# In_proj scan states: first two chunks summed in PSUM, and one decay load issued one tap later

## The diff under test

Three things change. (1) The weights of the first chunk's tokens decay to the end of the second chunk (`cs_two`, the sum of two chunk totals, is the bias of their exponential), and the products of the first two chunks accumulate in one half of a PSUM bank; that sum is the first entering state, and VectorE copies it instead of forming it from two halves. (2) The third chunk's state is put in the other half of bank 4, not in bank 3. (3) `load_cs(1)` is issued after `tap0(1, 0)`, not before `b_tokens(0)`.

```diff
--- before.py
+++ after.py
@@ -386,8 +386,8 @@
         pe.wait_ge(k.xtok_done, g * 4 + 4)
         pe.wait_ge(k.cbm_done, g + 1)
         for c in range(3):
-            out = ps[:, 4, c * 256:(c + 1) * 256] if c < 2 else ps[:, 3, 0:256]
-            last = pe.matmul(out, k.btok[:, c, :], k.xdd[:, c, :], start=True, stop=True)
+            half = slice(256, 512) if c == 2 else slice(0, 256)
+            last = pe.matmul(ps[:, 4, half], k.btok[:, c, :], k.xdd[:, c, :], start=(c != 1), stop=(c != 0))
         last.then_inc(k.state_ready, 1)
 
     def ssd_3(g):
@@ -844,11 +844,12 @@
         act.activation(k.dtr[:, :], k.dtl[:, :], ACT.Exp, scale=-1.0).then_inc(k.dt_exp, 1)
 
     def decay_sums():
-        act.wait_ge(k.cs_done, 4)
+        act.wait_ge(k.cs_done, 5)
         act.dma_start(k.d_cs, k.cs[:, :]).then_inc(k.cs_stored, 16)
         for c in range(4):
             t = slice(c * SC, (c + 1) * SC)
-            act.activation(k.dtw[:, t], k.cs[:, t], ACT.Exp, scale=-1.0, bias=k.cs[:, (c + 1) * SC - 1:(c + 1) * SC]).then_inc(k.dt_exp, 1)
+            bias = k.cs[:, (c + 1) * SC - 1:(c + 1) * SC] if c else k.cs_two[:, :]
+            act.activation(k.dtw[:, t], k.cs[:, t], ACT.Exp, scale=-1.0, bias=bias).then_inc(k.dt_exp, 1)
 
     def load_cs(g):
         if g >= 2:
@@ -941,9 +942,9 @@
             decay_sums()
             act.wait_ge(k.cs_stored, 16)
             load_cs(0)
-            load_cs(1)
             b_tokens(0)
             tap0(1, 0)
+            load_cs(1)
             tap0(1, 1)
             high(2, 0)
             exps(0)
@@ -1284,6 +1285,8 @@
             t = slice(c * SC, (c + 1) * SC)
             dve.tensor_tensor_scan(out=k.cs[:, t], data0=k.ones[0:NH, :], data1=k.dta[:, t], initial=0.0,
                                    op0=ALU.mult, op1=ALU.add).then_inc(k.cs_done, 1)
+        dve.wait_ge(k.cs_done, 4)
+        dve.tensor_tensor(k.cs_two[:, :], k.cs[:, SC - 1:SC], k.cs[:, 2 * SC - 1:2 * SC], ALU.add).then_inc(k.cs_done, 1)
 
     def dt_columns():
         dve.wait_ge(k.dt_exp, 7)
@@ -1329,17 +1332,11 @@
         dve.wait_ge(k.e_done, g * 3 + 3)
         if g:
             dve.wait_ge(k.yoff_ready, g)
-        for c in (1, 2):
-            w = k.dec[g % 2][:, :, c - 1:c].to_broadcast([P, HG, 64])
-            before = ps[:, 4, 0:256] if c == 1 else k.hst[:, 0, :]
-            own.link(dve.tensor_tensor(k.htmp[:, :].rearrange("p (h d) -> p h d", h=HG),
-                                       before.rearrange("p (h d) -> p h d", h=HG), w, ALU.mult))
-            added = ps[:, 4, 256:512] if c == 1 else ps[:, 3, 0:256]
-            ins = dve.tensor_tensor(k.hst[:, c - 1, :], k.htmp[:, :], added, ALU.add)
-            if c == 1:
-                own.link(ins)
-            else:
-                ins.then_inc(k.state_done, 1)
+        w = k.dec[g % 2][:, :, 1:2].to_broadcast([P, HG, 64])
+        own.done(dve.tensor_copy(k.hst[:, 0, :], ps[:, 4, 0:256]))
+        own.link(dve.tensor_tensor(k.htmp[:, :].rearrange("p (h d) -> p h d", h=HG),
+                                   ps[:, 4, 0:256].rearrange("p (h d) -> p h d", h=HG), w, ALU.mult))
+        dve.tensor_tensor(k.hst[:, 1, :], k.htmp[:, :], ps[:, 4, 256:512], ALU.add).then_inc(k.state_done, 1)
 
     def ssd_4(g):
         dve.wait_ge(k.ydiag_ready, g + 1)
@@ -1753,7 +1750,7 @@
                 with ExitStack() as s3:
                     k.wdt = sb(s3, "wdt", [P, KT * NH])
                     k.wdt_hi, k.wdt_lo = (sb(s3, x, [P, KT * NH], F32R) for x in ("wdt_hi", "wdt_lo"))
-                    k.acc = sb(s3, "acc", [P, SEQ])
+                    k.acc, k.cs_two = sb(s3, "acc", [P, SEQ]), sb(s3, "cs_two", [NH, 1])
                     k.dtx, k.dta, k.dte, k.dtu, k.dt_, k.dtr, k.cs, k.dtmask = (
                         sb(s3, x, [NH, SEQ]) for x in ("dtx", "dta", "dte", "dtu", "dt_", "dtr", "cs", "dtmask"))
                     k.dtl, k.dtw = k.acc[0:NH, :], k.dtu
```

## The computation

```python
da_cs = jnp.cumsum(dt * a.reshape(G, J), axis=2)
xdt = x * dt[..., None]
...
y_diag = jnp.einsum('bclsg,bclsgj,bcsgjp->bclgjp', cb, lmat, xdt)
decay_to_end = jnp.exp(da_cs[:, :, -1:] - da_cs)
states = jnp.einsum('bclgn,bclgj,bclgjp->bcgjpn', bm, decay_to_end, xdt)
chunk_decay = jnp.exp(da_cs[:, :, -1])

def step(h, inp):
    st, dec = inp
    return dec[..., None, None] * h + st, h
...
y_off = jnp.einsum('bclgn,bclgj,bcgjpn->bclgjp', cm, jnp.exp(da_cs), states_in)
return (y_diag + y_off).reshape(b, L, N_SSM_HEADS, P)
```

## Where the time went without the edit

| what | value |
|---|---|
| time, median of 3 runs | 629.87 us |
| profiled execution: its time | 628.49 us |
| profiled execution: its span | 626.2 us |
| PE busy | 604.7 us (97%) |
| DVE busy | 417.8 us (67%) |
| ACT busy | 338.8 us (54%) |
| chain that ended last | PE 71%; DVE 15%; ACT 8%; issue 5%; DMA 1% |
| granted TensorE clock of the cores | 0.994 to 0.998 |
| `csb<-cs_scratch` loads | 8, median 5.0 us from issue to landing |

### Its profile

One profiled execution on the slowest core, in us unless ns is written; L12 is line 12 of the kernel. 1 busy time (PEld: TensorE's weight loads), 2 busy tenths in 40 slices (PEclk: granted clock), 3 DMA queues, 4 the chain that ended last, 5 costly groups with the idle time before them and its releaser, 6 DMA issues.

```text
span 626.2 us, 10571 instructions; the slowest of 8 cores (624.0 to 626.3 us)
## 1 busy us (share of the span) xinstructions
PE 604.7 (97%) x3963; PEld 508.8 (81%) x3963; DVE 417.8 (67%) x882; ACT 338.8 (54%) x706; POOL 11.6 (2%) x26
## 2 busy tenths in 40 slices
PE   7999799999999999999999999999999999999995
PEld 6798779897979798989999999999999988333341
DVE  4787868686868777575568899999656462134352
ACT  4674773738374755544666666668547251133341
POOL 0000000000000000000020000000003000000000
PEclk9999989999999999999999999999999999999998
DMA  8834343433335351589948576677870944899992
GB/s 240 297 142 132 108 128 97 141 105 131 108 129 129 107 182 54 140 253 335 355 162 261 182 246 219 209 241 246 259 230 18 272 132 141 276 285 329 343 323 68
DMA packets 37803, 121.43 MB, mean 194 GB/s; under 512 B 4408, under 2 KB 8698, under 8 KB 37754
## 3 DMA queue, kind: packets, MB, share of 16 engines
q1 hardware_dynamic: 33482, 116.50, 58.4%
q10 hardware_dynamic: 4272, 4.28, 2.7%
HBM read 120.43 MB, written 0.33 MB: 193 GB/s over the span
## 4 chain that ended last, share of the span: by engine, by line
PE 71%; DVE 15%; ACT 8%; issue 5%; DMA 1%; DVEq 0%; ACTq 0%; SPq 0%
PE ps L305 9%; PE ps L730 9%; PE ps L320 9%; PE ps L299 5%; PE ps L297 5%; PE ps L298 5%; PE ps L321 4%; DVE cv L1517 3%; DVE fwlo L275 3%; PE ps L561 3%; PE ps L754 3%; PE ps L669 2%; PE ps L597 2%; PE ps L590 2%; PE ps L408 1%
## 5 line engine op out<-in xcount | busy, mean ns | idle before, releaser
L297 PE MATMUL ps<-hs,whi 128*128 128x512 f32 x192 | 78.4, 408 | 0.0
L299 PE MATMUL ps<-hs,wlo 128*128 128x512 f32 x192 | 75.6, 394 | 0.0
L298 PE MATMUL ps<-hs,whi 128*128 128x512 f32 x192 | 75.4, 393 | 0.0
L320 PE MATMUL ps<-hs0h,fwhi 128*128 128x388 f32 x232 | 69.0, 366 | 0.6 <-DVE fwlo L275 0.6
L1245 DVE SCALAR_TENSOR_TENSOR cacc<-xbc,par,cacc 128x511 f32<-128x511 f32 (+3 forms) x96 | 63.8, 666 | 6.1 <-ACT cacc L865 3.8
L305 PE MATMUL ps<-hw,raw 128*128 128x194 f32 (+1 forms) x384 | 66.2, 328 | 0.0
L305 PEld LDWEIGHTS ps<-hw,raw 128*128 128x128 f32 x384 | 64.1, 189 | 0.6
L321 PE MATMUL ps<-hs0h,fwlo 128*128 128x194 f32 x232 | 58.5, 252 | 0.0
L275 DVE TENSOR_TENSOR fwlo<-more,fwhi 128x1024 fp32r<-128x1024 f32 x39 | 47.1, 1221 | 16.6 <-ACT fwhi L269 16.6
L320 PE MATMUL ps<-fh,fwhi 128*128 128x384 f32 x176 | 50.8, 361 | 0.8 <-DVE fwlo L275 0.5
L269 ACT ACTIVATE fwhi<-more 128x1024 fp32r<-128x1024 f32 x39 | 41.1, 1053 | 18.8 <-PE ps L321 18.8
(11 more groups left out here) (245 smaller groups left out, 1189.4 us busy)
## 6 DMA issues: line engine op xcount, KB each, us to landing
raw<-in_slabs SPq DMA_DIRECT2D x112, 512.0 KB, 6.3
more<-in_slabs SPq DMA_DIRECT2D x104, 512.0 KB, 7.2
csb<-cs_scratch ACTq DMA_DIRECT2D x8, 514.0 KB, 5.0
h<-in_x SPq DMA_DIRECT2D x8, 256.0 KB, 8.4
par<-in_par SPq DMA_DIRECT2D x1, 306.0 KB, 10.3
rows<-in_rows SPq DMA_DIRECT2D x1, 256.0 KB, 3.7
out<-down SPq DMA_DIRECT2D x2, 128.0 KB, 2.3
wdt<-in_wdt SPq DMA_DIRECT2D x1, 128.0 KB, 4.6
```

Of the source, the lines that this page charges most:

```text
L297: pe.matmul(ps[:, bank, :], wh, k.hs[:, c, 0, :], start=(c == 0), stop=False)
L298: pe.matmul(ps[:, bank, :], wh, k.hs[:, c, 1, :], start=False, stop=False)
L299: return pe.matmul(ps[:, bank, :], wl, k.hs[:, c, 0, :], start=False, stop=(c == KT - 1))
L320: pe.matmul(ps[:, bank, 0:2 * width], k.fwhi[i][:, w], halves, start=start, stop=False, skip_group_check=True)
```

## A guess before measuring

TensorE was taken to bound the kernel in in_proj, with only its waits to win: 2.5 to 2.9 us of 3.0 us, counted as 2.5, so 629.9 - 2.5 = 627.4 us, 8 times in 10 between 626.3 and 629.2 us.

## Measured

Change in run time: -0.46%.

| | before | after |
|---|---|---|
| time, undisturbed runs | 629.71 to 629.87 us | 626.41 and 627.89 us |
| ratio, with its 95% interval | 1 | 0.9954 [0.9938, 0.9971] |
| profiled execution: time, span | 628.49, 626.2 us | 626.41, 624.0 us |
| spans of the 8 cores | 624.0 to 626.3 us | 620.8 to 624.0 us |
| PE busy / DVE busy on core 0 | 602.95 / 417.97 us | 601.16 / 414.01 us |

The change makes the kernel 0.46% faster: 0.0046 times 629.8 us is 2.9 us, with 1.8 to 3.9 us inside the interval. In some executions of both kernels the granted clock of a die falls to about 0.95 and the time rises to 649 us or more; the times and ratios here leave those out.

A forecast was written before the change was run, and what follows sets the result against it.

The forecast's parts named there:

- The bound: In in_proj TensorE is nearly always busy and bounds the kernel; only its waits can be won.
- The length of the new chain: VectorE, chunk states to second entering state: two linked operations behind a copy, about 1.26 us, ending 0.58 us earlier.
- What that is worth: TensorE's off-diagonal products: five of eight groups wait, 3.0 us in total; 2.5 to 2.9 us of it goes.
- The third group, counted as nothing: One of three groups without the TensorE wait: the shorter chain frees VectorE alone there, counted as nothing.
- The discount to 2.5 us: Some gain may be lost where another operation sets TensorE's next wait, so 2.5 us is counted.
- The added addition in the first group: Small dependent VectorE addition ahead of the decays' product: adds 0.1 to 0.3 us, taken up by about 1.0 us slack.
- The later load costs nothing: Second group's load, issued at about 56.2 us while ScalarE waits: issue is free, rows wanted some 9 us later.
- The slower outcome that the prediction named: Later load lands after ScalarE wants it, delaying TensorE's slabs by 2 to 3 us: about 631 us; no chance given.

## Review

### Why the prediction was right, and where its sizes were off

The main cause of the measured gain is the shorter chain on VectorE between the chunk states and the semaphore that releases TensorE's off-diagonal products. It fell from 1.84 to 1.28 us in the fourth group and from 1.85 to 1.25 us in the first, and in the five groups in which TensorE had been waiting for it that time came off TensorE's schedule: the two stretches of TensorE's work that hold those waits became 2.93 us shorter, and the measured gain is 2.9 us (ratio 0.9954, interval 0.9938 to 0.9971). With the state part of the change alone the kernel had a ratio of 0.9959 to the one before.

- **The bound: TensorE, and only its waits can be won.** Right. VectorE's busy time fell by 4.0 us over the kernel, and that by itself is worth nothing: with an unused product of 0.42 us added to each group behind the semaphore, VectorE was busy 417.13 us, near the 417.97 us of the kernel before, and the ratio stayed at 0.9957. With the same product ahead of the semaphore it was 0.9998.
- **The length of the new chain: 1.26 us, ending 0.58 us earlier.** Right: 1.28 us measured, 0.56 us shorter. The estimate rested on how close independent operations start to each other (0.34 us) against linked ones (0.46 us); after the change the copy and the product stand 0.34 us apart. The Trainium skill, "VectorE: DVE Perf Modes", section "Two Vector instructions with no wait between them", says that a held instruction starts only when every earlier Vector instruction has finished. By its rule the product behind the copy is not held, as the inputs and outputs of both start at the same partition. This trace agrees: the copy takes 0.42 us and the product starts 0.34 us after it.
- **What that is worth: five waits of 0.50 to 0.76 us, cut by 0.50 to 0.58 us each, 2.5 to 2.9 us.** Right in its upper part; the lower end rested on a wait that was read too short. The prediction let a wait give no more than the idle time in the row of the products. The first and the eighth group waited 0.76 us there and wait 0.18 and 0.17 us now; the fourth, fifth and sixth waited 0.50, 0.53 and 0.49 us and show no idle time of the products now. That is 2.7 us. But the loads of the products' weights, with which TensorE starts, had stood idle longer: 0.74, 0.77 and 0.74 us in the fourth, fifth and sixth group, and 0.17, 0.18 and 0.17 us now. In the first group, before and after:

```profile
68.39 0.97 PEld L408 LDWEIGHTS ps<-ct,hst 128*128 128x128 f32 x8 [1.00 <-DVE hst L1338]
```

```profile
67.28 0.97 PEld L408 LDWEIGHTS ps<-ct,hst 128*128 128x128 f32 x8 [0.42 <-DVE hst L1339]
```

Over the eight groups the idle time of these loads fell from 4.84 to 1.87 us, by 2.97 us, which is the 2.93 us of the stretches within 0.04 us (a load that waits for nothing shows 0.17 us too). From the first group's transposes to its off-diagonal products the kernel is 0.60 us faster, and the rounds that end at these products of the fourth, fifth, sixth and eighth group are 0.55, 0.58, 0.55 and 0.58 us shorter: nearly the whole 0.56 to 0.60 us of the chain each time. The third group, counted as nothing, gave 0.07 us. (The profile models the ends of products, so the idle time in their rows is the less exact of the two.)

- **The discount to 2.5 us, for a next wait set by another operation.** This is the term that was mis-sized. The waits of the other lines kept their lengths (1.0, 1.0, 0.8, 0.8 and 0.7 us after, 1.0, 1.0, 0.9, 0.8 and 0.7 us before), none took the gain back, and the 2.9 us at the top of the sum came through. The predicted 627.4 us was some 0.5 us above the 626.9 us that the ratio gives (0.9954 times 629.8 us), inside the stated 626.3 to 629.2 us.
- **The added addition in the first group goes into slack.** Right. It takes 0.15 us, and the first exponential starts 0.61 us after the last sum instead of 0.44 us, so the delay is 0.17 us. The rows after:

```profile
50.02 1.36 DVE L1286 TENSOR_TENSOR_SCAN cs<-ones,dta 32x128 f32<-32x128 f32 x4
51.41 0.15 DVE L1289 TENSOR_TENSOR cs_two<-cs 32x1 f32<-32x1 f32 x1
51.99 0.40 ACT L852 ACTIVATE dtu<-cs,cs_two 32x128 f32<-32x128 f32 x1 [3.54 <-DVE cs_two L1289]
...
53.31 0.68 DVE L1294 TENSOR_TENSOR dtu<-dtu,dt_ 32x512 f32<-32x512 f32 x1 [1.75 <-ACT dtu L852]
54.81 0.24 PE L420 MATMUL ps<-ident,dt_ 32*128 32x32 f32 x1
```

The product of the decays ends at 53.99 us and TensorE begins to turn these columns at 54.81 us: 0.82 us of slack are left of 1.01 us.

- **The later load costs nothing.** Right in its effect, wrong in its place. The prediction put the issue at about 56.2 us, behind the tap; the trace has it at 54.69 us, while ScalarE still runs the copy ahead of the tap:

```profile
54.47 0.49 ACT L904 ACTIVATE btok<-ps 128x384 f32<-128x384 f32 x1 [1.19 <-PE ps L375]
54.69 0.37 ACTq L858 DMA_DIRECT2D csb<-cs_scratch  x1
54.85 0.80 ACT L866 ACTIVATE cacc<-xbc,par 128x512 f32<-128x512 f32 x1
```

Before the change the two loads were issued from 53.57 to 54.52 us. With the load moved alone the kernel had a ratio of 0.9999 (0.9988 to 1.001). The landing times show why it is neither good nor bad:

```profile
csb<-cs_scratch ACTq DMA_DIRECT2D x1, 514.0 KB, 6.3
```

```profile
csb<-cs_scratch ACTq DMA_DIRECT2D x1, 514.0 KB, 3.8
...
csb<-cs_scratch ACTq DMA_DIRECT2D x1, 514.0 KB, 8.4
```

These are the DMA issues of single loads: the first group's load before the change (6.3 us from issue to landing), then the first and the second group's after it (3.8 and 8.4 us). On core 0 the first load lands 2.5 us sooner after its issue, but the cores differ by more than that in either kernel: it took 3.5 to 7.1 us on the eight cores before (mean 5.4) and 3.6 to 7.4 us after (mean 5.5), so the missing neighbour did not speed it up. The second lands at 54.69 + 8.4 = 63.1 us and is wanted at 65.12 us. The slower outcome that the prediction named, this load landing later than ScalarE's need, was 2.0 us away on core 0 and 1.4 us on the nearest core.

The load that came close was the first group's. After the change it landed 0.03 us ahead of ScalarE's need on core 1 (3.68 us ahead on core 0). In the kernel with the load moved alone it was late on core 1, landing 7.6 us after its issue:

```profile
61.56 1.08 ACT L882 ACTIVATE e<-csb 64x388 f32<-64x388 f32 x2 [0.31 <-DMA csb<-cs_scratch]
```

There the first group's stretch took 15.05 us in place of 14.81 us. So a late load does cost TensorE time, 0.24 us for a wait of 0.31 us. Whether the order of the two loads has a part in this is not shown: with both loads issued together and only the states changed, the margin on one core was 0.03 us as well.

### What to carry to other kernels

Where TensorE is busy 97% of the time and waits a few tenths of a microsecond at a fixed point of each round, look up the chain of small dependent operations that ends each of those waits and count its links: here two linked operations and a free-standing copy, in place of four linked ones, gave 0.55 to 0.60 us in each round that waited. Let an accumulation in PSUM do an addition if its weights can be put into an operand that is made anyway, here by one other bias of an exponential. Sum the waits round by round and cap the gain of each at the wait that is there, and read that wait at the weight load and not only at the products: in the fourth round they showed 0.74 and 0.50 us, and 0.55 us were gained. The three groups without a wait of the products gave 0.07 us together, and work put back behind the release cost nothing that the runs show.

### What the runs showed of the hardware that was not expected

A gain of 2.9 us could not be read from the spans of single cores, because TensorE's granted clock takes 1.6 us from some cores in one place, in both kernels. The stretch from 75 to 88 us, before the change on core 0, on core 3, and after it on core 3 (us, PE busy, granted clock, DMA share, GB/s):

```profile
75.00:88.00 13.00, 11.17 (x52) 0.87 0.72 234
```

```profile
75.00:88.00 13.00, 11.18 (x58) 1.00 0.72 184
```

```profile
75.00:88.00 13.00, 11.18 (x52) 0.87 0.74 221
```

0.87 is a mean over the stretch: from 81 to 83 us on core 0 before the change it is 0.50, the lower of its two levels (1.2 instead of 2.4 GHz), after TensorE had stood idle five times since 66 us, for 0.76 to 0.99 us each. Core 3 of the same run has the same five waits and no dip, so what picks the core stays open. The products of full slabs then start 0.43 us apart instead of 0.23 us. From the off-diagonal products (L408) of the first group to those of the second a core with this dip needs 95.00 - 68.39 = 26.61 us, one without it 92.28 - 67.28 = 25.00 us. Core 0 had it before the change and not after, core 3 the other way round. The start of the first group's transposes moved too, 0.5 us earlier on core 0 and 1.2 us later on core 3, and over the eight cores it is 53.6 us in the mean before and 53.5 us after. So core 0's span fell by 5.1 us where core 3's fell by 0.2 us (624.2 to 624.0 us). Stretches between two fixed instructions at equal clock gave 2.93 us on core 0 and 2.94 us on core 3 (on core 3 the stretch from the first group's transposes to its off-diagonal products fell from 14.81 to 14.22 us, the one between these products of the second and the eighth group from 174.62 to 172.27 us).
